# A decoder step with product-key experts on one core: dense stages by groups of token tiles, interleaved with the expert stage

## Chip, cores and metric

One core of one Trainium2 chip. The metric is the device time of one execution in microseconds (us), lower is better. All data is float32; the indices are uint32.

## What is computed

One layer for 1024 prompt tokens and 32 sample tokens (8 sequences of 4), model width 1024. Cut to what matters:

```python
n = rmsnorm(x)                                   # both groups of tokens
q, k, v, u, vc, qm, gates = split(n @ w_in)
a_swa   = window attention of 128 + self (8 q heads, 2 kv heads, sinks, ALiBi)
a_chunk = u * (tril(W_s) @ rmsnorm(gelu(vc)) + b)   # chunks of 128 positions
a_mem   = attention of 4 heads into 256 memory tokens
h = x + sum_j(sigmoid(gates_j + b_j) * (a_j @ w_branch_j)) @ w_out
n2 = rmsnorm(h)
qq = n2 @ w_q                                    # 8 heads, two halves of 128
s1, s2 = scores of the halves against 128 sub-keys; top 16 of each; top 16 of the 256 sums
e = 16 expert numbers per head; g = softmax(scores)
y = rmsnorm(h + sum_e g_e * gelu(n2 . peer_u[e]) * peer_v[e])
```

`peer_u` and `peer_v` hold 16384 rows of 1024 values each. A token needs 8 x 16 = 128 rows of each table, so the two gathers of all tokens move 1107 MB. Caches of window and memory keys and values are returned too.

## The kernel before

The tokens stand in nine tiles: eight of 128 prompt tokens and one of 32 sample tokens. The program has two halves, one after the other.

**Dense half, stage by stage over all 1056 tokens.** First `tile_a` (PE L514): norm, transposition, values, chunk values and the spatial gate, tile by tile, and the memory keys and values. Then `block_b` (PE L565, ACT L939): 13 blocks of 128 features, each from eight matmuls over three thirds of 352 tokens. Then `tile_c` (PE L617, DVE L1235): the two attentions of the prompt, tile by tile, scores of the next tile ahead of the probabilities of this one; then the sample's attentions. Then `unit` (PE L723, ACT L1017, DVE L1306): 24 gate units (8 output blocks x 3 branches), each with eight gate matmuls, four branch matmuls, a sigmoid on ACT and one or two operations on DVE, again in thirds of 352 columns. The merged blocks go to DRAM (`m_scratch`). Every weight is loaded once; the gate weights come through a ring of three slots.

**Expert half, tile by tile.** A tile has 128 slots (8 heads x 16 rows); a batch is four slots, so a tile has 32 batches. Per slot GpSimd gathers a row of `peer_u` and one of `peer_v` for each of the 128 tokens (`rows`, L1645: 0.5 MB each) into rings of two batches. DVE forms the dot product with `n2` (`dot`, L1463), ACT the gelu (`gelu`, L1064), DVE multiplies by the weight (`weigh`, L1472), ACT makes a diagonal matrix of it (`make_diag`, L1068) and PE adds diagonal x row to a sum in PSUM (`add_v`, L816, two matmuls of 512 columns a slot). The sample tile spreads its 32 tokens x 128 slots over the partitions and has eight batches.

While a tile's experts run, the next tile is prepared: `tile_e` (PE L831, ACT L1078, DVE L1491) puts its output projection (`front_h`), second norm, queries (`front_q`), key scores (`front_keys`) and the search for the best keys (`keys_first`, `keys_second`, `pairs_best`, `rows_found`, `experts`) between the batches. In each batch DVE runs two dots, `weigh` of the batch before, two dots:

```python
                for b in range(OPEN):
                    dot(BATCHES * n + b, b, (0, 1))
                    if b:
                        weigh(BATCHES * n + (b - 1), NB * (b - 1), b - 1, weights)
...
                    dot(BATCHES * n + b, b, (2, 3))
```

Each engine runs its own program in order; semaphores tie them. Both halves are written with hardware loops over tiles, pairs of heads and blocks. SP issues all loads and stores but the gathers.

Of the kernel before, what the change touches and what calls it, by code (L numbers as in the profile page):

```python
# [8 lines left out]
ALU = mybir.AluOpType  # L25
ACT = mybir.ActivationFunctionType
AX = mybir.AxisListType
# [11 lines left out]
THIRD = TOKENS // 3  # L39
# [24 lines left out]
NB = 4  # L64
OPEN = 8
PER_PAIR = (SLOTS // NB - OPEN) // PAIRS
BATCHES = SLOTS // NB
GROUPS = P // SAMPLE
assert GROUPS * SAMPLE == SLOTS and GROUPS == PAIRS and OPEN * NB == SAMPLE
PACKED = 16 * (GROUPS - 1 + 2 * GROUPS)  # L70
LAST = BATCHES * PTILES + OPEN - 1
STAGES = 2 + 2 * PAIRS
RESERVED = 6
ARENA = 52640
LOWEST = -3.0e38

FQ, FM, FK, FU = 0, GQ, GQ + MH, GQ + MH + 1
FEATS = FU + CG  # L80


class Steps:


    def __init__(self, eng, sem):
        self.eng, self.sem, self.base, self.n = eng, sem, 0, 0
        self.last = None

    def add(self, ins, signal=None, after=None):  # L90

        if signal is not None:
            self.last = (signal, after)
            return ins.then_inc(signal, 1)
        self.last = None
        self.n += 1
        return ins.then_inc(self.sem, 1)

    def settle(self):

        if self.last:
            assert self.last[1] is not None
            self.eng.wait_ge(*self.last)
        elif not isinstance(self.base, int) or self.base + self.n:
            self.eng.wait_ge(self.sem, self.base + self.n)

    @contextmanager
    def loop(self, first, end, per):

        with self.eng.Fori(first, end) as i:  # L110
            start, outer = self.n, self.base
            self.base, self.last = outer + i * per - first * per, None
            yield i
            assert self.n - start == per, (self.n - start, per)
            self.base, self.last = outer, None
        self.n = start + (end - first) * per


def build(nc, t):

    ctx = ExitStack()
    with ctx:
# [4 lines left out]


        def keep(name, shape, dt=F32):
            return ctx.enter_context(nc.sbuf_tensor(f"{name}_sb", [P, *shape], dt))  # L130

        ident = keep("ident", [P])
        idents = keep("idents", [SAMPLE])
        nothing = keep("nothing", [512], BF16)
        norm1_col, mem_norm_col = keep("norm1_col", [DC]), keep("mem_norm_col", [DC])
        eps = keep("eps", [1])
        stat = keep("stat", [16])
        iota16 = keep("iota16", [K])
        arena = keep("arena", [ARENA])

        class Region:


            def __init__(self, at=0):
                self.at = at

            def take(self, *shape, dt=F32):
                n = int(np.prod(shape)) // (2 if dt == BF16 else 1)
                a = arena[:, self.at:self.at + n]
                self.at += n  # L150
                assert self.at <= ARENA, self.at
                if dt != F32:
                    a = a.bitcast(dt)
                names = "abcd"[:len(shape)]
                if len(shape) > 1:
                    kw = {names[k]: shape[k] for k in range(1, len(shape))}
                    a = a.rearrange(f"p ({' '.join(names)}) -> p {' '.join(names)}", **kw)
                return a

        r = Region()  # L160
        xnT = r.take(DC, PADDED)
        feats_at = r.at
        feats = r.take(FEATS, PADDED)
        spT_at = r.at
        spT = r.take(CG, PADDED)
        v_nat = r.take(TILES, KVW)
        mkT_at = r.at
        mkT = r.take(MH, MEM)
        mv = r.take(MT, MW)
        w_ring_at = r.at  # L170
        w_ring = r.take(NBR, DC + BC, P)
        w_ring_end = r.at
        swa_bias_at = r.at
        swa_bias = r.take(HEADS, 2 * P)
        smp_bias = r.take(KV, P + SAMPLE)
        chunk_g = r.take(CW)
        chunk_b = r.take(CG, P)
        chunk_b_smp = r.take(CG, SAMPLE)
        ws_T = r.take(CG, P)
        ws_T_smp = r.take(CG, SAMPLE)  # L180
        gate_b = r.take(DC * NBR)
        sinks = r.take(HEADS)
        smp_sinks = r.take(KV)
        knat = r.take(2, KVW)
        row = r.take(8, HEADS)
        temps_at = r.at + 504

        a = Region(feats_at)
        w_vvc = a.take(DC, KVW + CW)
        w_mem = a.take(DC, 2 * MW)  # L190
        assert a.at <= feats_at + FEATS * PADDED
        a = Region(temps_at)
        x_t = a.take(D)
        xs = a.take(D)
        squares = a.take(D)
        xn_tile = a.take(DC, P)
        vc_gelu = a.take(CW)
        vc_n = a.take(CW)
        vc_squares = a.take(CW)
        mk_nat = a.take(MT, MW)  # L200

        c = Region(temps_at)
        qs = c.take(FK, P)
        ks = c.take(2 * P)
        vs = c.take(2, KVW)
        sc = c.take(2, HEADS, 2 * P)
        scT = c.take(KV, 2, GQ, P)
        msc = c.take(2, MH, MEM)
        mscT = c.take(MH, MT, P)

        s = Region(w_ring_at)
        kcT = s.take(B, P)
        cv = s.take(B, KVW)
        cache_ring = [s.take(MH * MEM) for _ in range(2)]
        assert s.at <= w_ring_end
        s = Region(temps_at)
        cache_ring += [s.take(MH * MEM) for _ in range(2 * B - RESERVED - 2)]
        smp_sT = s.take(KV, P)
        smp_snT = s.take(KV, P)
        smp_s = s.take(KV, P + SAMPLE)  # L220
        smp_pT = s.take(KV, P)
        smp_pnT = s.take(KV, P)
        smp_m = s.take(MEM)


        q_step, p_step = P + T, P + MH * T
        q_apart = Region(spT_at).take(B * MH * q_step)
        p_apart = [Region(mkT_at).take(B * p_step)]
        assert mkT_at + B * p_step <= w_ring_at
        s = Region(swa_bias_at)  # L230
        p_apart.append(s.take(B * p_step))
        smp_o = s.take(MW)
        assert s.at <= swa_bias_at + HEADS * 2 * P

        d = Region(spT_at)
        sig = d.take(TOKENS)
        prod = d.take(TOKENS)
        merged = d.take(PADDED)
        assert d.at <= w_ring_at

        e = Region(temps_at)
        w_out = e.take(DC, D)
        subT = e.take(2, NK)
        norm2_g, final_g = e.take(D), e.take(D)
        g_next, g_cur = e.take(SLOTS), e.take(SLOTS)
        i_next, i_cur = e.take(SLOTS, dt=U32), e.take(SLOTS, dt=U32)
        e = Region()
        w_q = e.take(DC, PH * 2 * P)
        u_ring = e.take(2, NB, D)
        v_ring = e.take(2, NB, D)  # L250
        m_tile = e.take(DC, P)
        h_next, h_cur = e.take(D), e.take(D)
        n2_next = e.take(D)
        n2_cur = ps[:, 2:4, :].rearrange("p a n -> p (a n)")
        n2T = e.take(DC, P)
        q_nat = e.take(4 * P)
        dump = q_nat.bitcast(BF16)
        y = h_cur
        qT = e.take(4, P)
        rest = e.take(4, NK)  # L260
        sv = e.take(4, K)
        si = e.take(4, K, dt=U32)
        sif = e.take(4, K)
        cand = e.take(2, K * K)
        cand2 = rest.rearrange("p (h k) n -> p h (k n)", h=2)
        cv16 = e.take(2, K)
        ci16 = e.take(2, K, dt=U32)
        hilo = e.take(2, 2, K, dt=U32)
        hilof = e.take(2, 2, K)
        match = cand.rearrange("p h (k a) -> p h k a", k=K)  # L270
        picked = e.take(2, 2, K)
        shifted = e.take(2, K)
        raised = e.take(2, K)
        i_packed, g_packed = e.take(SAMPLE, dt=U32), e.take(SAMPLE)
        stage_open = e.take(OPEN * NB, dt=U32)
        stage_pair = e.take(2, PER_PAIR // 2 * NB, dt=U32)
        act4, gelu4, c4 = e.take(2, NB), e.take(2, NB), e.take(2, NB)
        diag = e.take(2, NB, P)
        norm = e.take(8)
        assert e.at <= temps_at, e.at  # L280


        act_, dve_, pool_ = sem("act_steps"), sem("dve_steps"), sem("pool_steps")
        passed = sem("waits_passed")
        chunk_in, consts_in, cols_in = sem("chunk_in"), sem("consts_in"), sem("cols_in")
        made = sem("made")
        x_in, mean_sq, rstd, scaled, xT_mm, xn_ready, xn_kept = (sem(n) for n in (
# [35 lines left out]
        def cols(n):  # L323

            return bass.ds(n * P, P)
# [1496 lines left out]
```

## Time and profile before

| what | value |
|---|---|
| median of two runs | 3989.86 us (3989.03 to 3990.70) |
| the profiled execution | 3993.17 us, of which its span is 3991.1 us |
| mean granted TensorE clock in the span | 0.943 |
| busy PE / DVE / ACT / POOL | 3446.9 / 2123.5 / 757.1 / 2068.5 us |
| HBM read / written | 1180.89 / 11.34 MB |

The page divides the span into 40 slices and gives the busy share of each engine in tenths. A window row gives the length of a stretch, then for each engine the busy time and in brackets the number of instructions, then the granted clock of TensorE (1.00 is full speed), the mean busy share of the 16 DMA engines (packets overlap a little, so that full engines show up to 1.03) and the bandwidth. PE is the matmul engine, PEld its weight load. An f32 matmul shows as two passes, so two rows or counts. `L822` is line 822 of the kernel.

### The profile page before, as it was taken

To read this page: it belongs to the slowest core of one execution; us is meant where nothing else is said; L and a number is where in the kernel's file an instruction comes from. 1 tells how busy PE (TensorE), PEld (TensorE's weight loads), DVE (VectorE), ACT (ScalarE), POOL (GpSimd) and SP (SyncE) were. 2 spreads that over 40 slices of the span, in tenths; PEclk is the share of its full clock that TensorE was granted. 3 is DMA by queue.
4 is the path that set the end of the run, shared out by engine and by line. 5 is a ranking of instruction groups with operands and counts; after the bars stand their busy time and mean duration, and the time that the engine had idled before them with its cause. 6 is when DMAs were issued, how large, how long until landed. Compare 5 with 4: busy or idle time off the path is not lost.

```text
span 3991.1 us, 36145 instructions
## 1 busy us (share of the span) xinstructions
PE 3446.9 (86%) x9296; PEld 1702.9 (43%) x9308; DVE 2123.5 (53%) x5187; ACT 757.1 (19%) x2004; POOL 2068.5 (52%) x2276
## 2 busy tenths in 40 slices
PE   7899799999878889888888988888888888888886
PEld 4565566666533333333333333333333333333331
DVE  2102801111177675766667576667657656766674
ACT  1101500000022112112112221211221221222111
POOL 1000100000046767777776776776677767767765
PEclk8998989999989989999999999999999999899988
DMA  3111041111189999999999999999999999999988
GB/s 131 51 37 43 0 159 52 37 51 37 53 311 351 408 387 399 409 398 385 409 410 375 402 410 390 390 410 407 374 408 410 399 380 410 386 381 404 409 345 341
DMA packets 334294, 1192.25 MB, mean 299 GB/s; under 512 B 37280, under 2 KB 46336, under 8 KB 333728
## 3 DMA queue, kind: packets, MB, share of 16 engines
q0 software_dynamic: 304128, 1107.43, 70.8%
q1 hardware_dynamic: 30128, 84.36, 5.9%
q8 instruction: 19, 0.31, 0.0%
q14 instruction: 19, 0.16, 0.0%
HBM read 1180.89 MB, written 11.34 MB: 299 GB/s over the span
## 4 chain that ended last, share of the span: by engine, by line
PE 31%; DVE 20%; issue 7%; DMA 6%; POOL 4%; ACT 1%; DVEq 1%; ACTq 0%; POOLq 0%
PE ps L822 24%; DVE arena_sb L1468 9%; DMA arena_sb<-peer_u,arena_sb 5%; PE ps L794 4%; POOL arena_sb L1646 3%; PE ps L777 2%; DVE arena_sb L1411 1%; DVE arena_sb L1416 1%; DVE arena_sb L1380 1%; DVE arena_sb L1368 1%; DVE arena_sb L1370 1%; DVE arena_sb L1365 1%; PE ps L808 1%; ACT arena_sb L1072 1%; DVE arena_sb L1377 1%
## 5 line engine op out<-in xcount | busy, mean ns | idle before, releaser
L822 PE MATMUL ps<-arena_sb 128*128 128x512 f32 (+1 forms) x4224 | 2037.3, 634 | 414.1 <-ACT arena_sb L1072 395.9
L1468 DVE SCALAR_TENSOR_TENSOR arena_sb<-arena_sb,ps 128x1024 f32<-128x1024 f32 x1056 | 1265.2, 1219 | 680.4 <-DMA arena_sb<-peer_u,arena_sb 656.2
L822 PEld LDWEIGHTS ps<-arena_sb 128*128 128x128 f32 (+1 forms) x4224 | 823.8, 200 | 1551.5 <-issue 1000.2
L1646 POOL DMA_INDIRECT arena_sb<-peer_v,arena_sb x1056 | 1005.2, 952 | 424.9 <-issue 292.8
L1646 POOL DMA_INDIRECT arena_sb<-peer_u,arena_sb x1056 | 998.3, 945 | 381.7 <-issue 274.9
L1072 ACT ACTIVATE arena_sb<-ident_sb,arena_sb 128x128 f32<-128x128 f32 x1024 | 326.1, 390 | 899.0 <-DVE arena_sb L1476 888.9
L732 PE MATMUL ps<-arena_sb 128*128 128x352 f32 x1152 | 352.6, 459 | 0.6 <-DVE arena_sb L1296 0.6
L1678 POOL COPY arena_sb<-arena_sb 128x32 uint32<-128x32 uint32 x8 | 1.7, 217 | 630.5 <-DVE arena_sb L1444 630.5
L794 PE MATMUL ps<-arena_sb 128*128 (+1 forms) x576 | 275.7, 605 | 17.9 <-issue 16.7
L732 PEld LDWEIGHTS ps<-arena_sb 128*128 128x128 f32 x1152 | 218.8, 190 | 124.3 <-ACT arena_sb L1023 1.7
L571 PE MATMUL ps<-arena_sb 128*128 128x352 f32 x624 | 184.8, 459 | 0.8 <-DVE arena_sb L1182 0.8
L734 PE MATMUL ps<-arena_sb 128*128 128x352 f32 x576 | 182.2, 459 | 0.0
L1317 DVE TENSOR_TENSOR arena_sb<-ps,arena_sb 128x352 f32<-128x352 f32 x48 | 25.2, 525 | 293.9 <-ACT arena_sb L1023 293.9
L794 PEld LDWEIGHTS ps<-arena_sb 128*128 128x128 f32 x576 | 111.8, 195 | 159.2 <-issue 159.2
L1066 ACT ACTIVATE arena_sb<-arena_sb 128x4 f32<-128x4 f32 x264 | 53.7, 204 | 653.6 <-DVE arena_sb L1468 653.5
L571 PEld LDWEIGHTS ps<-arena_sb 128*128 128x128 f32 x624 | 118.5, 190 | 66.9 <-issue 1.0
L734 PEld LDWEIGHTS ps<-arena_sb 128*128 128x128 f32 x576 | 109.4, 190 | 61.0
L1023 ACT ACTIVATE arena_sb<-ps,arena_sb 128x352 f32<-128x352 f32 x72 | 39.9, 554 | 476.0 <-PE ps L734 476.0
L777 PE MATMUL ps<-arena_sb 128*128 128x512 f32 x256 | 114.8, 591 | 0.0
L1365 DVE MAX8 arena_sb<-ps 128x8 f32<-128x128 f32 x144 | 32.1, 286 | 151.2 <-PE ps L808 150.8
L1191 DVE TENSOR_TENSOR arena_sb<-arena_sb x4 | 5.0, 1258 | 182.1 <-ACT arena_sb L943 182.1
L1314 DVE TENSOR_TENSOR arena_sb<-ps,arena_sb 128x352 f32<-128x352 f32 x24 | 12.6, 525 | 167.2 <-ACT arena_sb L1023 117.5
(213 smaller groups left out, 2131.5 us busy)
## 6 DMA issues: line engine op xcount, KB each, us to landing
arena_sb<-w_d SPq DMA_DIRECT2D x24, 768.0 KB, 4.3
arena_sb<-peer_u,arena_sb POOLq DMA_INDIRECT x1056, 7.9
arena_sb<-peer_v,arena_sb POOLq DMA_INDIRECT x1056, 8.0
arena_sb<-x SPq DMA_DIRECT2D x18, 512.0 KB, 6.1
arena_sb<-w_q SPq DMA_DIRECT2D x4, 2048.0 KB, 17.7
arena_sb<-w_b SPq DMA_DIRECT2D x13, 512.0 KB, 3.3
m_scratch<-arena_sb SPq DMA_DIRECT2D x8, 576.0 KB, 3.8
arena_sb<-w_mem SPq DMA_DIRECT2D x1, 4096.0 KB, 12.8
```

The lines of the kernel that those rows point to most:

```text
L571: last = mm(ps[:, 5 + th, 0:THIRD], w_ring[:, slot, c, :], xnT[:, c, th * THIRD:(th + 1) * THIRD], start=c == 0, stop=c == DC - 1)
L732: mm(ps[:, th, 0:THIRD], w_ring[:, j, c, :], xnT[:, c, part], start=c == 0, stop=c == DC - 1)
L734: last = mm(ps[:, 3 + th, 0:THIRD], w_ring[:, j, DC + c, :], branch[:, c, part], start=c == 0, stop=c == BC - 1)
L777: last = mm(h_ps[:, half, :], m_tile[:, c, :], w_out[:, c, half * 512:(half + 1) * 512], start=c == 0, stop=c == DC - 1)
L794: last = mm(ps[:, 6:7, :], n2T[:, c, :], w_q[:, c:c + 1, bass.ds(p * 4 * P, 4 * P)], start=c == 0, stop=c == DC - 1)
L808: last = mm(ps[:, 6, k * NK:(k + 1) * NK], qT[:, k, :], subT[:, k % 2, :], start=True, stop=True)
L822: last = mm(ps[0:M, half, :], diag[:, b % 2, j, 0:M], v_ring[:, b % 2, j, half * 512:(half + 1) * 512], start=False, stop=False, skip_grou ...
L1066: A.add(fn(gelu4[:, b % 2, :], act4[:, b % 2, :], ACT.Gelu), gelus)
L1072: A.add(fn(diag[:, b % 2, j, 0:M], (ident if M == P else idents)[:, :], ACT.Copy, scale=c4[:, b % 2, j:j + 1]), diags)
L1365: V.add(v.max(sv[:, k, 0:8], s4[:, k, :]))
L1468: V.add(v.scalar_tensor_tensor(u, u, 1.0, n2_cur, ALU.mult, ALU.mult, accum_out=act4[:, b % 2, j:j + 1]), dots, 4 * batch + (j + 1))
L1646: g.indirect_dma_start(ring, None, t[table], bass.IndirectOffsetOnAxis(index, 0)).then_inc(s, 16)
```

## The change

The dense half is no longer run for all tokens at once. The tiles form four groups, (0), (1, 2), (3, 4, 5), (6, 7, 8). The dense work of the first group and the first pair of heads of tile 0 come first. Then the experts of the tiles run, and into the steps (batches) of one group the dense units of the next group are put, a list written by `build_steps` from a table of costs: group 1 into the 32 steps of tile 0, group 2 into the 64 of tiles 1 and 2, group 3 into the 96 of tiles 3 to 5. The last steps of a group hold no units. Tiles 6, 7 and the sample tile hold only the key search.

With it go these: all weights are loaded once per group, through one ring of two slots (`weight_loads`; a slot is four blocks, two gate units, a half of the output projection or four queries); queries are computed transposed for a whole group, stored to DRAM and loaded per tile and pair of heads; h goes through DRAM too; sigmoid becomes tanh with halved arguments; the dense units share five PSUM banks in turn; in tile 0 two of four v rows of a batch, and in tiles 1 to 5 one of four, are added by DVE instead of PE; gathers read their indices in place, without staging copies; all loops are written out.

```diff
+GROUP_TILES = ((0,), (1, 2), (3, 4, 5), (6, 7, 8))
+VECTOR_SLOTS = ((0, 2), (0,), (0,), ())
+def build_steps():
+    steps = []
+    units = with_first_keys(0)
+    at = units.index(("experts", 0, 0)) + 1
+    steps += [(None, [u]) for u in units[:at]]
+    left = units[at:]
+    for g, tiles in enumerate(GROUP_TILES):
+        spread = with_first_keys(g + 1) if g + 1 < NG else []
...
+            for b in range(mine):
+                n += 1
+                while spread and done < total * n / (batches - 4):
+                    done += COST[spread[0][0]]
+                    units[b].append(spread.pop(0))
+                steps.append((BATCHES * t + b, units[b]))
...
@@ the same lines end the programs of SP, PE, ACT and DVE @@
+            for n, units in STEPS:
+                if n is not None:
+                    expert(n)
+                for u in units:
+                    if u[0] in DO:
+                        DO[u[0]](*u[1:])
@@ PE @@
+            def gate(g, i, j):
+                k, W = NBR * i + j, tokens(g)
+                wait_w(("d", g, k // 2))
...
+                pe.wait_ge(*free("gate", g, i, j))
+                for c in range(DC):
+                    last = mm(bank("gate", g, i, j)[:, 0:W], w[:, c, :], xnT[:, c, 0:W], start=c == 0, stop=c == DC - 1)
+                last.then_inc(f_mm, 1)
+                pe.wait_ge(*free("proj", g, i, j))
+                branch = (FQ, FU, FM)[j]
+                for c in range(BC):
+                    last = mm(bank("proj", g, i, j)[:, 0:W], w[:, DC + c, :], feats[:, branch + c, 0:W], start=c == 0, stop=c == BC - 1)
+                last.then_inc(f_mm, 1)
...
+            def expert(n):
...
+                n -= 1
...
+                    pe.wait_ge(v_in[n % 2][j], 16 * (n // 2 + 1))
+                    pe.wait_ge(diags, TENSOR_ROWS[NB * n + j + 1])
+                    for half in range(2):
+                        last = mm(ps[0:M, half, :], diag[:, n % 2, j, 0:M], v_ring[:, n % 2, j, half * 512:(half + 1) * 512],
+                                  start=opens, stop=closes)
+                    last.then_inc(v_mm, 1)
@@ ACT @@
+            def expert(n):
...
+                    act.wait_ge(c4_ready, n)
...
+                    for j in range(NB):
+                        if j not in on_vector(x):
+                            A.add(fn(diag[:, (n - 1) % 2, j, 0:M], (ident if M == P else idents)[:, :], ACT.Copy,
+                                     scale=c4[:, (n - 1) % 2, j:j + 1]), diags, TENSOR_ROWS[NB * (n - 1) + j + 1])
...
+                    act.wait_ge(dots, NB * (n + 1))
+                    A.add(fn(gelu4[:, n % 2, :], act4[:, n % 2, :], ACT.Gelu), gelus, n + 1)
@@ DVE @@
+            def gate(g, i, j):
...
+                dve.wait_ge(*gone("gate", g, i, j))
+                dve.wait_ge(f_mm, upto("proj", g, i, j))
+                a = bank("proj", g, i, j)[:, 0:W]
+                if j == 0:
+                    V.add(v.scalar_tensor_tensor(merged[:, i, 0:W], sig[:, k % 2, 0:W], 1.0, a, ALU.add, ALU.mult), *left("proj", g, i, j))
+                else:
+                    V.settle()
+                    V.add(v.scalar_tensor_tensor(prod[:, 0:W], sig[:, k % 2, 0:W], 1.0, a, ALU.add, ALU.mult), *left("proj", g, i, j))
+                    V.settle()
+                    ins = v.tensor_tensor(merged[:, i, 0:W], merged[:, i, 0:W], prod[:, 0:W], ALU.add)
...
+            def expert(n):
...
+                if n < TOTAL:
+                    dot(n, (0, 1))
+                if n:
+                    weigh(n - 1)
...
+                dot(n, (2, 3))
```

## Rows read from the trace of the kernel before

**Rows 1.** Page, part 2: busy tenths of PE and DMA in 40 slices

```profile
PE   7899799999878889888888988888888888888886
...
DMA  3111041111189999999999999999999999999988
```

**Rows 2.** Windows: length; busy PE, PEld, DVE, ACT, POOL; clock; DMA share; GB/s

```profile
0.00:1130.00 1130.00, 1033.42 (x3770) 666.08 (x3773) 230.77 (x379) 166.13 (x419) 48.89 (x84) 0.95 0.18 64
562.00:1083.00 521.00, 520.95 (x1750) 332.09 (x1750) 61.92 (x118) 40.64 (x72) 0.00 (x0) 1.00 0.13 48
1260.00:1360.00 100.00, 83.20 (x188) 36.22 (x187) 71.01 (x203) 21.38 (x59) 74.43 (x81) 0.91 1.03 410
2189.50:2530.90 341.40, 291.30 (x669) 126.65 (x669) 225.11 (x566) 71.10 (x191) 245.64 (x267) 0.95 1.01 398
3558.40:3893.00 334.60, 289.05 (x666) 125.46 (x665) 218.11 (x552) 69.50 (x186) 233.60 (x253) 0.94 0.98 385
3893.00:3991.00 98.00, 65.66 (x134) 14.70 (x133) 46.64 (x87) 16.03 (x49) 56.73 (x61) 0.87 0.87 342
```

**Rows 3.** Page head and DMA view: queues (packets, MB, share), issues (KB each, us)

```profile
span 3991.1 us, 36145 instructions
...
q0 software_dynamic: 304128, 1107.43, 70.8%
...
q8 instruction: 19, 0.31, 0.0%
...
arena_sb<-w_d SPq DMA_DIRECT2D x24, 768.0 KB, 4.3
arena_sb<-peer_u,arena_sb POOLq DMA_INDIRECT x1056, 7.9
...
arena_sb<-w_q SPq DMA_DIRECT2D x4, 2048.0 KB, 17.7
arena_sb<-w_b SPq DMA_DIRECT2D x13, 512.0 KB, 3.3
...
arena_sb<-w_vvc SPq DMA_DIRECT2D x1, 2560.0 KB, 9.6
```

**Rows 4.** Chain that ended last: start, length, what; two runs of 16 passes

```profile
1839.11 8.83 PE ps L822 x16
...
1852.24 6.87 PE ps L822 x16
```

**Rows 5.** Timeline of one batch, 1836 to 1840 us: start, length, what, idle

```profile
1836.08 1.22 DVE L1468 SCALAR_TENSOR_TENSOR arena_sb<-arena_sb,ps 128x1024 f32<-128x1024 f32 x1
...
1837.23 1.22 DVE L1468 SCALAR_TENSOR_TENSOR arena_sb<-arena_sb,ps 128x1024 f32<-128x1024 f32 x1
...
1838.37 0.16 DVE L1476 TENSOR_TENSOR arena_sb<-arena_sb 128x4 f32<-128x4 f32 x1
...
1838.66 1.28 ACT L1072 ACTIVATE arena_sb<-ident_sb,arena_sb 128x128 f32<-128x128 f32 x4 [7.47 <-DVE arena_sb L1476]
...
1839.11 1.24 PE L822 MATMUL ps<-arena_sb 128*128 128x512 f32 x2 [3.98 <-ACT arena_sb L1072]
```

**Rows 6.** Windows (columns as in rows 2): PE's idle stretch and what follows

```profile
1835.00:1839.10 4.10, 0.13 (x1) 0.00 (x0) 3.83 (x9) 0.44 (x2) 3.19 (x4) 1.00 0.97 311
1840.00:1843.40 3.40, 3.40 (x5) 1.33 (x4) 3.40 (x7) 0.20 (x1) 1.87 (x2) 0.50 0.97 365
```

**Rows 7.** Lines: count, busy us and mean ns of one, idle before

```profile
L1317 DVE TENSOR_TENSOR arena_sb<-ps,arena_sb 128x352 f32<-128x352 f32 x48 | 25.2, 525 | 293.9 <-ACT arena_sb L1023 293.9
...
L943 ACT ACTIVATE arena_sb<-ps 128x352 f32 x39 | 18.1, 464 | 168.0 <-PE ps L571 168.0
...
L959 ACT ACTIVATE arena_sb<-arena_sb 128x256 f32<-128x256 f32 (+1 forms) x64 | 30.7, 482 | 16.3 <-DVE arena_sb L1211 16.2
L1040 ACT ACT_TABLE_LOAD x18 | 23.1, 1283 | 0.3
...
L1206 DVE TENSOR_REDUCE arena_sb<-arena_sb 128x8 f32<-128x2048 f32 x7 | 16.0, 2287 | 0.2
```

## What the change should do to the time, before it was run

> **What bounds the kernel now.** I read the page's 40 slices first, then stretches by windows, then the chain and the timeline of one batch. The slices show two halves [rows 1]. In the first eleven PE is busy and the DMA engines are nearly idle; from the twelfth on it is the other way round: the DMA engines are full. The windows put the border at 1130 us [rows 2]: before it 64 GB/s, after it about 400. In the dense half PE is the bound. The gate stage has 1750 matmul passes, nearly all of 352 columns, in 521 us at clock 1.00, with no idle time [rows 2]. In the expert half the gathers are the bound: undisturbed they run at 410 GB/s and a DMA share of 1.03. A batch is 8 gathers of 128 rows of 4 KB, 4.19 MB, so 10.24 us; a whole tile of 32 batches takes 341.4 us, or 334.6 us where no next tile is prepared [rows 2]. The 1107 MB of gathers need 2701 us at that rate [rows 3], and nothing below that is possible. So the dense half hides nothing, and the change can win at most its 1130 us less a first group's share. The question is what the expert stage becomes when dense work sits in it.
>
> **What is removed.** Dense work ahead of the first gather, except for the first tile. That lead-in is worked out with 0.84 ns for a column of a pass (6.87 us for 16 passes of 512 columns [rows 4], two passes to an f32 matmul): loads and first norm 19, blocks, values and chunk 41, memory keys and values 35, attention 26, 24 gate units 76 (6.3 for two, the refill of a slot, not PE's 5.3), output and second norm 22, twelve queries and the first key pair 36; sum 255, and 3 to the first rows. **258 us instead of 1130**: 872 us saved.
>
> **What is added to DMA.** Each group loads its weights again: w_b 13 x 512 KB, w_vvc 2560, w_d 24 x 768, w_q 4 x 2048 KB [rows 3] and w_out, 4096 KB by its shape, are 40.9 MB, 100 us of DMA for each of three groups. Queries, h, x and caches add an estimated 116 us in all (some 47 MB by their shapes, part of it in 512-byte pieces). The stretches where dense work runs (tile 0; 1 and 2; 3 to 5) thus have floors of 328 + 100 + 22 = 450, 655 + 100 + 35 = 790 and 983 + 100 + 59 = 1142 us.
>
> **What is added to PE's order.** This decides. Every engine runs the same list: the batch's expert work, then the dense units put into that step. In step n DVE does two dots, weighs batch n-1, adds the vector rows, does two more dots, then its units. PE's v matmuls of a step wait for that weighing and for ACT's diagonals. A gate unit ends on DVE (it waits for PE's projection). So DVE cannot begin the next step's dots until PE's last unit of this step is done, and PE then has nothing to do until DVE and ACT have come round. Before, the dense stage had its own stretch and PE had no such gap. The price of one round is in the timeline [rows 5]: first dot at 1836.08, weighing 1838.37, diagonals 1838.66, PE 1839.11: 3.0 us. Ahead of it stand DVE's two gate instructions, 0.525 us each at 352 columns [rows 7], and the last pass draining: 4.1 to 4.4 us a step. There is more: that same idle, 3.98 us before 1839.11, is followed by a stretch at half clock, 1.2 instead of 2.4 GHz [rows 6]; the 16 passes begun there took 8.83 us against 6.87 [rows 4]. I take 1.8 us for it. Units that end on ACT (blocks, queries) cost less: copy 0.46, diagonal 0.39 and waits, 1.2 us, no clock loss.
>
> Prices of a unit on PE, for 256, 384 and 288 columns: block or query 16 passes, 3.4, 5.2, 3.9 us; gate with projection 24 passes, 5.2, 7.7, 5.8; v row 1.72 (two, three and three rows a batch on PE, the rest go to DVE, which has room: 225 of 341 us busy in a tile [rows 2], and one or two adds of some 1.2 a batch). Attention: DVE's tail over the scores an estimated 4.7 (one of its maxima is 2.29 [rows 7]), ACT's table load 1.28 and twelve exponentials 0.48 apiece [rows 7], DVE's two divisions an estimated 4.1, and in the same steps DVE's own dots and key search (some 14 a pair: 225 us less 128 dots of 1.22 and the moves, over four pairs [rows 2, 5]); about 17, 20 and 14 us for the three steps of a tile.
>
> Summed by stretch, in us, for the three groups (steps 0-31, 32-95, 96-191):
> - load, norm and transposition of x: 34, 25, 45
> - blocks and values: 69, 130, 141 (the last the DMA floor of 12 steps with 7 MB of weights)
> - chunk norm and spatial gate: 22, 55, 71
> - attention: 67, 155, 114; sample attention: 210 (14 steps; the caches come through two slots)
> - gates: 24 x 5.2 + 11 steps x (3.4 + 5.9) = 227; 24 x 7.7 + 20 x (5.2 + 6.2) = 413; 24 x 5.8 + 24 x (5.2 + 6.0) + 3 x 10.2 = 438
> - output and second norm: 59, 113, 148
> - queries: 89, 160, 185
> - four steps without units: 38 each.
>
> That is 605, 1089 and 1390, **3084 us against DMA floors of 2382**. Tiles 6 and 7 hold no dense work: 2 x 334.6; the sample tile 98 [rows 2]. 258 + 3084 + 669 + 98 = 4109, and with the 2 us that lie around the span (3993.2 against 3991.1) **about 4110 us**, 3% above the profiled run's 3993 (which is 3 us above the median). The gain of 872 goes into the longer expert stage.
>
> Bounds of what the trace doesn't show. Attention, norms and sample chains (1145 of the 3084) I have only as sums of rows; from below they cost their DMA floors, about 740, from above my sum and a sixth, 1330. The half clock costs from 0 to 1.8 us in 55 gate and 11 output steps, 0 to 119 us; I take 1.8, since the row's idle of 3.98 us is the nearest to these. Lead-in: 225 to 300.
>
> Weight loads share the engines with gathers. Before, a query weight part of 2 MB landed in 17.7 us among three others [rows 3]; a gate load is 1.57 MB for two units, 10 to 15 us of PE besides the v rows, so even 17.7 us is covered there. The Trainium skill (DMA: Bandwidth & Descriptors, Queues, rings and completion order) says that a DMA engine goes round the queues it has work for, a packet at a time. By that a load gets about half, 7.7 us by 410 GB/s, and the sum stays; if it stood behind the gathers instead, each would be late by some 8 us and the sum would be nearer that of rival 3.
>
> **Rivals.**
> 1. *The stalls are absorbed* (faster). Place: gate and attention steps. The rings hold two batches, so DMA works on while PE waits; if DVE's dots of the next batch were done early, a step would cost the larger of PE work and gathers. All absorbed gives 4110 - 702 = 3408; half, 3760. It decides from 197 of the 702 us on. For it: DMA is full in every steady window, so data is there. Against: program order puts the gate ahead of the next dots, and no ring changes that.
> 2. *No clock loss* (within 2%). The dense steps are busier than those of before, and the clock may hold: 4110 - 119 = 3991. For it: the gate stage at 1.00 throughout. Against it are [rows 6].
> 3. *Weights or code come late* (slower still). All loops are gone, so the program is fetched once through: by the trace's 36145 instructions some 140 blocks of 256, where 19 packets of the instruction queue stand now [rows 3]. If 40 of PE's waited a gather's 7.9 us [rows 3], 4110 + 316 = 4426. The Trainium skill (Runtime: NRT & Kernel Launch, Instruction fetch mechanics) says that the sequencer fetches the next page while it runs the current one, and that a taken branch breaks this; by it the sum stays, and the straight code is the better case. No row shows it.
>
> **How the numbers follow.** Forecast, 4073 to 4370: 0.46. Rival 2 and what lies around it, 3913 to 4073: 0.28. Rival 1: 0.20, of which a third at 3850 to 3913. Rival 3: 0.06, above 4370. 3850 to 4370 leaves out 0.13 below and 0.06 above. Two per cent, about what a measurement of this kernel can tell, is 80 us: faster than 3913 0.20, same 0.28, slower than 4073 0.52.
>
> **What would show it.** First gather near 255 us. In the steps with gate units PE idles some 4 us a step, released by ACT's diagonals, and the DMA share falls to 0.6 or 0.7; with half-clock stretches behind it. Tile 6's first dot near 3340 us, from there 10.3 to 10.5 us a batch. A share near 1 in tiles 1 to 5 would prove rival 1; PE waiting for w_ring or for nothing the profile shows, rival 3. I would be wrong above all if DVE reaches the next weighing before PE ends its units.

## The result, and the profile after

The changed kernel takes **4235.12 us** (median of two runs, 4234.12 to 4236.12) against 3989.86 before: 1.0615 of the time, 95% interval 1.0569 to 1.066. The forecast was 4110, in a range up to 4370: the direction came out as forecast, and the loss is about twice the forecast one (245 us for 120). The profiled execution has a span of 4234.4 us. Of the four executions of the version with fillers below, one took 12993 us for a reason that is not known; its figures are those of the other three.

The page's slices first (PE's busy tenths, the granted clock, the DMA engines), to be set beside [rows 1]:

```profile
PE   5858687769867878889687688777788867777776
...
PEclk8979898889978888899898778989889989999899
DMA  4677678798866677789998799888889999999998
```

The two halves are gone, as the change means it: the first gather starts at 278 us. But over the first three quarters nothing is full for long. PE stands mostly at 6 to 8 tenths, its clock is below full in most slices, and DMA dips to 6 and 7 where the gate units of the first two groups lie, to 8 in those of the third.

Stretches of the changed kernel, by windows (columns as in [rows 2]). The lines are the lead-in, two pieces of it, the gate steps of the first group (ten of its eleven) and of the second, two pieces of one of the latter, the gate steps of the third group, and tiles 6 and 7:

```profile
0.00:285.00 285.00, 206.10 (x1274) 169.03 (x1275) 54.62 (x174) 47.05 (x112) 6.68 (x11) 0.87 0.57 200
61.00:75.00 14.00, 0.01 (x1) 0.04 (x1) 1.50 (x6) 8.35 (x13) 0.00 (x0) 0.57 0.64 239
75.00:120.00 45.00, 37.49 (x96) 18.98 (x96) 8.38 (x20) 3.45 (x5) 0.00 (x0) 0.79 0.15 55
493.00:709.00 216.00, 177.72 (x660) 128.18 (x659) 115.11 (x244) 26.04 (x61) 83.38 (x82) 0.90 0.80 280
1311.00:1740.00 429.00, 342.70 (x841) 173.31 (x839) 183.46 (x393) 50.85 (x120) 161.35 (x161) 0.86 0.70 244
1435.80:1439.60 3.80, 0.04 (x1) 0.00 (x0) 3.40 (x7) 0.48 (x2) 0.54 (x1) 0.84 0.00 0
1439.70:1447.80 8.10, 8.10 (x13) 3.55 (x14) 7.89 (x36) 0.61 (x3) 4.49 (x6) 0.66 0.67 206
2611.00:3053.00 442.00, 336.75 (x951) 191.39 (x950) 235.11 (x525) 59.27 (x149) 223.36 (x223) 0.89 0.86 313
3424.00:3772.00 348.00, 258.09 (x566) 109.84 (x565) 270.16 (x752) 70.64 (x185) 270.20 (x255) 0.91 1.01 393
3772.00:4132.00 360.00, 264.61 (x547) 105.79 (x546) 225.62 (x556) 62.51 (x177) 281.94 (x257) 0.91 1.00 377
```

In the gate step the sixth line is the gap: for 3.8 us PE does nothing, and DMA neither, since nobody empties the rings (POOL waits 8.97 us for a dot before its next issue). The seventh is what follows: a granted clock of 0.66 in the mean, so partly the half level. One round of that step as the timeline has it (start, length, engine, line, what, idle before and who ended it):

```profile
1433.10 2.74 PE L973 MATMUL ps<-feats_sb,w_ring_sb 128*128 128x384 f32 x8
...
1435.95 0.55 DVE L1437 SCALAR_TENSOR_TENSOR area_sb<-area_sb,ps 128x384 f32<-128x384 f32 x1 [13.93 <-PE ps L973]
1436.42 1.22 DVE L1556 SCALAR_TENSOR_TENSOR u_ring_sb<-u_ring_sb,n_cur_sb 128x1024 f32<-128x1024 f32 x1
...
1438.92 0.16 DVE L1566 TENSOR_TENSOR c_sb<-gelu_sb,g_all_sb 128x4 f32<-128x4 f32 x1
...
1439.12 0.98 ACT L1234 ACTIVATE diag_sb<-ident_sb,c_sb 128x128 f32<-128x128 f32 x3 [5.24 <-DVE c_sb L1566]
...
1439.66 8.16 PE L1033 MATMUL ps<-v_ring_sb,diag_sb 128*128 128x512 f32 x12 [3.82 <-ACT diag_sb L1234]
```

DVE waits 13.93 us for PE's projection (L973), does the gate product, two dots, the weighing; ACT makes diagonals; PE starts its vector rows after 3.82 us of idle time, and its 12 passes take 8.16 us. The same 12 passes take 5.31 us at full clock (a run below), so the half clock costs 2.85 us here.

PE's waits (us, times, longest), over the span, and then in the gate steps of the second and of the third group alone:

```profile
PE ps L1033 <- ACT diag_sb L1234: 672.3, 226, 9.4
PE ps L1033 <- DMA v_ring_sb<-peer_v,i_all_sb: 91.5, 60, 8.3
...
PE ps L1033 <- ACT diag_sb L1234: 79.0, 19, 5.8
...
PE ps L1033 <- ACT diag_sb L1234: 98.6, 25, 5.6
```

That is 4.16 and 3.94 us a wait; the ten gate steps of the first group have 38.3 us, 3.83 each.

From first dot to first dot, in us, with two versions from the experiments below (early weighing, and that with n2_cur in PSUM as well):

| stretch | forecast | changed | early weighing | and n2_cur in PSUM |
|---|---|---|---|---|
| up to the first dot | 258 | 284.8 | 286.8 | 284.5 |
| tile 0 | 605 | 645.1 | 572.5 | 570.5 |
| tiles 1, 2 | 1089 | 1123.9 | 951.4 | 938.5 |
| tiles 3 to 5 | 1390 | 1370.0 | 1202.0 | 1201.5 |
| tiles 6, 7 | 669 | 708.7 | 721.2 | 677.0 |
| sample tile, to the end | 98 | 101.8 | 104.3 | 100.6 |

### The profile page after: what moved, and what is told of

Same layout as the page of the kernel before. It is cut to its first block, busy times and chain, and to the rows that moved or that the text cites. A ratio compares the mean times of both kernels' runs of the same rounds, so it can differ in the third digit from the quotient of the medians.

```text
span 4234.4 us, 32049 instructions
## 1 busy us (share of the span) xinstructions
PE 3224.1 (76%) x9618; PEld 1738.3 (41%) x9618; DVE 2423.9 (57%) x5615; ACT 740.8 (17%) x1901; POOL 2306.1 (54%) x2118
## 4 chain that ended last, share of the span: by engine, by line
PE 47%; DVE 19%; POOL 14%; DMA 9%; issue 7%; ACT 3%; SPq 0%; DVEq 0%; ACTq 0%; POOLq 0%
PE ps L1033 21%; DVE u_ring_sb L1556 8%; PE ps L968 8%; POOL u_ring_sb L1645 7%; POOL v_ring_sb L1654 7%; PE ps L973 4%; PE ps L734 3%; PE ps L983 3%; PE ps L1004 3%; DMA v_ring_sb<-peer_v,i_all_sb 2%; DMA u_ring_sb<-peer_u,i_all_sb 2%; PE ps L751 1%; DMA qT_sb<-m_scratch 1%; ACT diag_sb L1234 1%; DVE h_buf_sb L1570 1%
## 5 line engine op out<-in xcount | busy, mean ns | idle before, releaser
L1033 PE MATMUL ps<-v_ring_sb,diag_sb 128*128 128x512 f32 (+1 forms) x3328 | 1816.9, 702 | 805.0 <-ACT diag_sb L1234 672.3
L1645 POOL DMA_INDIRECT u_ring_sb<-peer_u,i_all_sb x1024 | 1117.4, 1091 | 1274.0 <-DVE u_ring_sb L1556 724.7
L1556 DVE SCALAR_TENSOR_TENSOR u_ring_sb<-u_ring_sb,n_cur_sb 128x1024 f32<-128x1024 f32 x1056 | 1261.3, 1221 | 402.1 <-DMA u_ring_sb<-peer_u,i_all_sb 358.3
L1033 PEld LDWEIGHTS ps<-v_ring_sb,diag_sb 128*128 128x128 f32 (+1 forms) x3328 | 708.9, 222 | 1844.6 <-issue 1505.9
L1654 POOL DMA_INDIRECT v_ring_sb<-peer_v,i_all_sb x1024 | 1122.6, 1096 | 606.0 <-PE ps L1033 337.7
L1234 ACT ACTIVATE diag_sb<-ident_sb,c_sb 128x128 f32<-128x128 f32 x800 | 260.8, 391 | 1161.7 <-DVE c_sb L1566 1152.8
L968 PE MATMUL ps<-xnT_sb,w_ring_sb 128*128 128x128 f32 (+3 forms) x1536 | 359.3, 387 | 5.9 <-DMA w_ring_sb<-w_d 5.9
L1570 DVE SCALAR_TENSOR_TENSOR h_buf_sb<-v_ring_sb,c_sb,h_buf_sb 128x1024 f32<-128x1024 f32 x224 | 287.8, 1285 | 49.7 <-DMA v_ring_sb<-peer_v,i_all_sb 24.4
L968 PEld LDWEIGHTS ps<-xnT_sb,w_ring_sb 128*128 128x128 f32 x1536 | 263.2, 190 | 103.7 <-issue 23.7
L1004 PE MATMUL ps<-xnT_sb,w_ring_sb 128*128 128x128 f32 (+3 forms) x1024 | 243.0, 397 | 6.7 <-DMA w_ring_sb<-w_q 4.8
L1004 PEld LDWEIGHTS ps<-xnT_sb,w_ring_sb 128*128 128x128 f32 x1024 | 181.9, 200 | 71.5 <-issue 16.9
L734 PE MATMUL ps<-xnT_sb,w_ring_sb 128*128 128x128 f32 (+3 forms) x832 | 197.3, 398 | 8.8 <-DMA w_ring_sb<-w_b 6.1
L973 PE MATMUL ps<-feats_sb,w_ring_sb 128*128 128x128 f32 (+3 forms) x768 | 187.0, 386 | 0.0
L734 PEld LDWEIGHTS ps<-xnT_sb,w_ring_sb 128*128 128x128 f32 x832 | 147.2, 200 | 59.6 <-issue 12.5
L973 PEld LDWEIGHTS ps<-feats_sb,w_ring_sb 128*128 128x128 f32 x768 | 132.8, 190 | 40.5
```

Of the source, the lines that this page charges most:

```text
L734: last = mm(bank("block", g, n)[:, 0:W], w[:, c, :], xnT[:, c, 0:W], start=c == 0, stop=c == DC - 1)
L968: last = mm(bank("gate", g, i, j)[:, 0:W], w[:, c, :], xnT[:, c, 0:W], start=c == 0, stop=c == DC - 1)
L973: last = mm(bank("proj", g, i, j)[:, 0:W], w[:, DC + c, :], feats[:, branch + c, 0:W], start=c == 0, stop=c == BC - 1)
L1004: last = mm(bank("query", g, n)[:, 0:W], w[:, c, n % 4 * P:(n % 4 + 1) * P], xnT[:, c, 0:W], start=c == 0, stop=c == DC - 1)
L1033: last = mm(ps[0:M, half, :], diag[:, n % 2, j, 0:M], v_ring[:, n % 2, j, half * 512:(half + 1) * 512], start=opens, stop=closes)
L1234: A.add(fn(diag[:, (n - 1) % 2, j, 0:M], (ident if M == P else idents)[:, :], ACT.Copy, scale=c4[:, (n - 1) % 2, j:j + 1]), diags, TENSOR_ ...
```

## The experiments

**Break the round (early weighing).** In a step, DVE weighs its own batch right behind that batch's dots, and ACT makes gelu and diagonals at once; the vector rows on PE stay where they were, a step later, and find their diagonals ready.

```diff
 # DVE, expert(n)
-    if n:
-        weigh(n - 1)                 # c4 and the vector rows on DVE
+    if n:
+        add_rows(n - 1)              # only the vector rows on DVE
...
     dot(n, (2, 3))
+    weigh(n)                         # c4 of this batch
 # ACT, expert(n)
-    act.wait_ge(c4_ready, n)         # diagonals of batch n - 1, then gelu of n
+    A.add(fn(gelu4[:, n % 2, :], act4[:, n % 2, :], ACT.Gelu), gelus, n + 1)
+    act.wait_ge(c4_ready, n + 1)     # diagonals of batch n
+    if n >= 2:
+        act.wait_ge(v_mm, TENSOR_ROWS[NB * (n - 1)])
...
```

> Edit: the weighing of batch n and ACT's gelu and diagonals for it move from step n+1, behind DVE's last unit of step n, into step n, ahead of its units; nothing else changes. Theory (lockstep): in a gate step PE stands idle 3.8 to 4.4 us from its last projection pass to the diagonals and then runs its next 12 passes at half clock (8.16 us instead of 5.2 where I looked). Both should go, in some 66 gate and output steps, and 1 us in some 40 block and query steps: 66 x 5.9 + 40 = about 430 us less, unless DMA takes over as the bound. Floors by DMA were 450, 790 and 1142 us for the three groups. I expect 3780 to 3900 us, and gate steps of 13 to 14 us instead of 17 (288 columns). Rival (weights or gathers come late, the order is not the cause): gate steps stay at 17 to 20 us and the total above 4150 us. Rival (attention and norm chains are the larger loss): gates fall, but the total stays above 3950 us.

Measured: 3838.1 us, 0.9631 of the kernel before (0.9606 to 0.9655); 397 us less than the change as it was made. The three gate stretches fall from 216, 429 and 442 us to 163, 304 and 338, the output stretches by some 55 us in all. Tiles 6 and 7, which hold no dense units, lose 12 us. The waits, and the same place in a gate step:

```profile
PE ps L1033 <- DMA v_ring_sb<-peer_v,i_all_sb: 326.0, 187, 7.5
...
PE ps L1033 <- ACT diag_sb L1243: 36.4, 9, 7.4
```

```profile
1342.51 0.16 DVE L1565 TENSOR_TENSOR c_sb<-gelu_sb,g_all_sb 128x4 f32<-128x4 f32 x1 [0.27 <-ACT gelu_sb L1236]
...
1342.70 0.98 ACT L1243 ACTIVATE diag_sb<-ident_sb,c_sb 128x128 f32<-128x128 f32 x3 [0.23 <-DVE c_sb L1565]
...
1344.08 2.74 PE L973 MATMUL ps<-feats_sb,w_ring_sb 128*128 128x384 f32 x8
1346.66 5.31 PE L1033 MATMUL ps<-v_ring_sb,diag_sb 128*128 128x512 f32 x12
```

The diagonals are there before the projection ends, PE goes on without a gap, and its 12 rows take 5.31 us. PE's wait for diagonals falls by 636 us. Of that 235 come back as waits for gathers, which are now what is late next, and some 140 as other waits, so that PE's idle time falls by 262 us. Its busy time falls as well, from 3224 to 3090 us for the same 9618 passes, since they run faster. The two together are the 396 us between the profiled spans. The round is the cause.

**The half clock alone (fillers).** PE multiplies by zeros in the gap, so that it isn't idle when the rows come.

```diff
 # PE, expert(n), ahead of the vector rows
+    if n in GATED and batch_in_tile(n):
+        for k in range(4):
+            mm(ps[0:4, k % 2, :], zeros[:, :], norm2_g[:, 0:512], start=False, stop=False)
```

> Edit: in a step behind one with gate units, PE runs four matmuls of 512 columns by a zero matrix into the open sum ahead of the vector rows (they add zero); they should take 3.4 us at full clock, inside the idle time of 3.8 to 4.4 us. Nothing else changes. Theory (half clock behind the idle): the rows behind then run at full clock, 1.8 to 3 us less in each of 57 gate steps: 100 to 170 us less, 4065 to 4135. Rival (the half clock costs nothing on the path, or the idle is not what lowers it): 4230 us or more, since the fillers can only delay the rows.

Measured: 4153.8 us (1.0404, 1.0378 to 1.0429), 81 us less. The gate stretches fall by 17, 40 and 31 us, 88 in the 54 steps that a filler can help: 1.6 us a step. A filler that runs late delays the rows, so the half clock may have cost somewhat more. The granted clock of the gate steps rises to 0.98 in the second group and in the third (0.86 and 0.89 in the change as it was made):

```profile
1297.90:1687.20 389.30, 366.66 (x988) 169.06 (x987) 183.41 (x393) 50.85 (x120) 171.46 (x161) 0.98 0.76 268
2558.20:2969.20 411.00, 379.08 (x1139) 192.06 (x1138) 235.41 (x526) 59.27 (x149) 235.75 (x221) 0.98 0.91 335
```

A pass of the rows (lines view: busy, mean ns, idle before) takes less in the mean, the changed kernel first:

```profile
L1033 PE MATMUL ps<-v_ring_sb,diag_sb 128*128 128x512 f32 (+1 forms) x3328 | 1816.9, 702 | 805.0 <-ACT diag_sb L1234 672.3 <-DMA v_ring_sb<-peer_v,i_all_sb 91.5 <-DVE h_buf_sb L1577 32.8
L1038 PE MATMUL ps<-v_ring_sb,diag_sb 128*128 128x512 f32 (+1 forms) x3328 | 1731.5, 674 | 620.7 <-ACT diag_sb L1239 475.0 <-DMA v_ring_sb<-peer_v,i_all_sb 103.4 <-DVE h_buf_sb L1582 33.3
```

So work that computes nothing makes the kernel 2% faster. Of the 397 us, the clock has some 81 by this run, and 134 by the fall of PE's busy time in the run before, which takes in the steps without gate units as well; the rest is the idle time itself.

**Are the weights late?** Each gate load leaves out all but 128 of its 1536 columns; every instruction of PE, ACT and DVE stays.

```diff
-    send(w_part(what, 0, 2, (DC + BC) * P), t["w_d"][2 * k:2 * k + 2].rearrange("n p c m -> p n (c m)"), here)
+    send(w_part(what, 0, 2, (DC + BC) * P)[:, :, 0:P],
+         t["w_d"][2 * k:2 * k + 2].rearrange("n p c m -> p n (c m)")[:, :, 0:P], here)
```

> Leaves out most of the gate weights: each gate load brings 128 of the 1536 columns, the rest of the slot keeps old values, so the gates are computed with wrong weights; PE, ACT and DVE run the same instructions. 36 loads of 1.57 MB fall to 0.13 MB. Theory (lockstep): the loads are covered by PE's work, so the time falls by 0 to 25 us (4210 to 4235). Rival (weights come late, or take DMA time that the gathers lack): gate stretches shorten by the 1.44 MB that each load no longer moves, 3.5 us by 410 GB/s, 36 x 3.5 = 127 us or more: 4110 us or less.

Measured: 4238.08 us, nothing gained from 69 MB less (48 loads less 1.44 MB each, 36 of them behind the lead-in, 52 MB). The gate stretches stay at 216, 429 and 446 us. Only the lead-in gets shorter, by 8 us, and tiles 3 to 5 take 6 us more. That rival is out for the change as it stands.

**Key search, one unit to a step.** The list of key units of tiles 6, 7 and 8 is laid out at five steps to a pair.

```diff
-    units[late + k * room // len(ks)].append(u)      # two DVE units in some steps
+    one.setdefault(max(0, 5 * i + min(k, 6) - 2 + (k == 0)), []).append(u)
```

> Edit: in the last group (tiles 6, 7 and the sample tile) the key search is laid out one DVE unit to a step, five steps to a pair, instead of two to a step in places; nothing else changes. Theory: steps of 14 to 16 us there are DVE's 5 us of dots and 9 us of two key units against 10.24 us of gathers. Tiles 6 and 7 took 709 us; 64 batches of 10.24 are 655. I expect 670 to 685 us for the two, so 4195 to 4212 in all. Rival (those steps are long for another reason, for instance table loads on ACT or late gathers): 4225 to 4240 us.

Measured: 4240.74 us (1.0612 to 1.0648), tiles 6 and 7 706.6 us instead of 708.7. My theory fell; probably a long step is taken up by the two batches in the rings, which no run shows. What these tiles wait for showed in POOL's lines (count, busy, mean ns, idle before), here of the changed kernel from 3424 to 4132 us and of the kernel before from 3200 to 3892 us, the same two tiles:

```profile
L1645 POOL DMA_INDIRECT u_ring_sb<-peer_u,i_all_sb x253 | 277.4, 1096 | 77.1 <-issue 77.1
L1654 POOL DMA_INDIRECT v_ring_sb<-peer_v,i_all_sb x256 | 271.8, 1062 | 78.0 <-issue 70.4 <-PE ps L1033 7.6
```

```profile
L1646 POOL DMA_INDIRECT arena_sb<-peer_v,arena_sb x254 | 242.8, 956 | 106.1 <-issue 71.1 <-PE ps L822 32.6 <-DVE arena_sb L1468 2.4
L1646 POOL DMA_INDIRECT arena_sb<-peer_u,arena_sb x253 | 239.4, 946 | 100.0 <-issue 66.5 <-DMA arena_sb<-arena_sb 10.4 <-POOL arena_sb L1694 10.4
```

In the changed kernel POOL waits for nearly nothing but its own 0.30 us between issues: it has become the pace, 8 x (1.08 + 0.30) = 11.0 us a batch against 10.24 of the gathers. Before, 8 x 1.25 = 10.0 left it some slack. The DMA share doesn't tell the two apart: it reads 1.01 and 1.00 in the windows of tiles 6 and 7, at 393 and 377 GB/s against the 410 of an undisturbed stretch. Why an issue takes longer shows in the timeline, changed kernel first, then the kernel before:

```profile
3916.85 2.72 POOL L1645 DMA_INDIRECT u_ring_sb<-peer_u,i_all_sb  x1 [0.30 <-issue]
...
3916.40 1.20 DVE L1556 SCALAR_TENSOR_TENSOR u_ring_sb<-u_ring_sb,n_cur_sb 128x1024 f32<-128x1024 f32 x1
...
3917.54 1.21 DVE L1556 SCALAR_TENSOR_TENSOR u_ring_sb<-u_ring_sb,n_cur_sb 128x1024 f32<-128x1024 f32 x1
```

```profile
2299.97 1.21 DVE L1468 SCALAR_TENSOR_TENSOR arena_sb<-arena_sb,ps 128x1024 f32<-128x1024 f32 x1
2300.14 0.94 POOL L1646 DMA_INDIRECT arena_sb<-peer_u,arena_sb  x1 [0.30 <-issue]
```

An issue that begins early in a dot of DVE doesn't go on until the dots are through, two of them here: it ends 0.81 us after the second. In tiles 6 and 7 issues that begin with 0.6 us or more of a dot still to come take 1.85 us in the mean (51 of them); in the kernel before 118 such issues take 0.94. The dot is the same instruction, but for one operand: n2_cur lies in PSUM before (line 254 there) and in SBUF after (line 374), which leaves two more banks to the dense units.

**n2_cur back in PSUM, and its control.** Two banks for n2_cur leave three for the dense units, and three need the exponentials of a tile ahead of the mixing of the tile before. The control has the three banks and that order alone.

```diff
-FBANKS = 5
+FBANKS = 3
-        out += [("mix", prompt[n - 1])]            # then exps
+        out += [("exps", t)]                       # then mix
 # and, not in the control:
-n2_cur = keep("n2_cur", D)
+n2_cur = ps[:, 5:7, :].rearrange("p a n -> p (a n)")
```

> The control to the run with n2_cur in PSUM: three banks for the dense units and the same order of exponentials and mixing, n2_cur in SBUF as in the changed kernel. A gate step holds two or four banks, which ACT and DVE free within 1 us each. Theory: 0 to 40 us slower than the changed kernel (4235 to 4275), all of it in steps with three units, and tiles 6 and 7 at 709 us. Rival (five banks let PE run ahead by much): over 60 us slower.

> Edit: the dots' second operand n2_cur goes from SBUF, where the changed kernel has it, to two PSUM banks, where the kernel before has it (ps 2:4); the dense units get three banks instead of five, and the exponentials of a tile come ahead of the mixing of the tile before, which three banks need. To be compared with the run that has the three banks alone. Theory: in tiles 6 and 7 POOL never waits (no gap above 0.35 us), so its issues set the pace: 8 of 1.06 to 1.10 us and 0.30 between them are 10.9 to 11.2 us a batch, the 10.9 and 11.25 measured. An issue that begins inside a dot of DVE ends 0.80 us after the dot, whichever gather it is; in the kernel before it takes 0.94 us inside a dot as outside. With n2_cur in PSUM the issue should take 0.94 again and a batch 10.2 to 10.8 us: tiles 6 and 7 690 us instead of 709, POOL's mean 0.95. Rival (issues wait for descriptors' room or for code): the mean stays at 1.08 and the tiles at 709.

Measured: the control 4234.31 us (1.0588 to 1.0623), the same as the change; n2_cur in PSUM 4179.5 us (1.0444 to 1.048), 55 less. Tiles 6 and 7 take 706.9 in the control and 678.7 us; the profiled spans differ by 48, 28 of them in these two tiles. POOL in them, control and then PSUM:

```profile
L1646 POOL DMA_INDIRECT u_ring_sb<-peer_u,i_all_sb x253 | 275.9, 1091 | 77.2 <-issue 77.2
L1655 POOL DMA_INDIRECT v_ring_sb<-peer_v,i_all_sb x256 | 271.7, 1061 | 78.7 <-issue 70.7 <-PE ps L1034 7.9
```

```profile
L1656 POOL DMA_INDIRECT v_ring_sb<-peer_v,i_all_sb x256 | 243.3, 951 | 115.0 <-issue 67.5 <-PE ps L1035 47.5
L1647 POOL DMA_INDIRECT u_ring_sb<-peer_u,i_all_sb x250 | 236.9, 948 | 78.4 <-issue 73.8 <-DVE u_ring_sb L1558 4.6
```

The issue is back at 0.95 us, and POOL waits for PE again. The placement of one operand costs about 50 us. The Trainium skill (SBUF — State Buffer, Who interferes with whom) says that a VectorE instruction with two inputs in SBUF contends with a GpSimd instruction that reads SBUF, and that such contention is an exclusive lock on the port pair that the two engines share. By that rule the issues, which read their indices from SBUF, should be held up by the dots of the changed kernel and not by those of before; the traces agree, 1.08 against 0.95 us in the mean.

**Both together.** The two edits above in one kernel.

> Edit: the early weighing (3838 us) and n2_cur in PSUM with three banks together. Theory: with the early weighing POOL is the pace over more of the span (tiles 6 and 7 took 721 us); freed of the dots it issues a batch in 8 x 1.24 = 9.9 us, under the 10.24 of the gathers. Tiles 6 and 7 at 690, the steps of the four empty and the block and query stretches some 2 to 5 per cent shorter: 3760 to 3810 us, if three banks cost nothing. Rival (three banks bind once PE no longer idles): 3838 or more.

Measured: **3778.41 us**, 0.9464 of the kernel before (0.9447 to 0.9481). This is the version that beats both kernels, by 211 and 457 us. Tiles 6 and 7 come to 677.0 us; by the control above three banks cost nothing.

**More rows on DVE.** `VECTOR_SLOTS = ((0, 2), (0, 2), (0, 2), ())` on the early weighing; then `((0, 2), (0, 2), (0,), ())` on both edits.

> Edit: the early weighing, and DVE takes two of a batch's four vector rows in groups 1 and 2 as well, where it took one. Theory: in the early weighing's gate steps PE is the bound again (15.2 us a step for 14.4 us of passes in the second group), so a row of 1.72 us less on PE shortens 47 gate steps and some 9 output steps: 70 to 95 us less, 3740 to 3770. Rival (the vector row's two SBUF operands hold up POOL's issues, and DVE's own time grows by 1.3 us a step): no gain, 3830 to 3870.

Measured: 3865.47 us (0.9668 to 0.9707), 27 slower than without. The second group gains (951 to 923 us), the third loses (1202 to 1237).

> Edit: the early weighing and n2_cur in PSUM (3778 us), and DVE takes two vector rows of a batch in the second group (tiles 1 and 2) as well. With two rows everywhere the second group fell from 951 to 923 us, its gate steps from 15.2 to 14.4 us, while the third rose from 1202 to 1237. Theory (PE bounds the gate steps of 384 columns, POOL is freed of the dots): the second group falls by 15 to 30 us from 938, the rest stays: 3750 to 3765. Rival (the second row's two SBUF operands cost POOL as much as PE gains): 3775 or more.

Measured: 3777.72 us (0.9454 to 0.9486), no change. The gate steps of the second group fall from 304 to 286 us, its output and query steps rise from 86 to 93 and from 142 to 153. Both rivals had the times right. The reason that they gave is shown in part. A vector row does hold up POOL as the dot did: in tiles 1 and 2 of this run 51 issues began with 0.6 us or more of such an add (L1574) still to come, and they took 1.72 us in the mean, nearly all of them ending 0.81 us after the add. But the mean of all issues in these tiles is 1.07 us against 1.04 without the second row, which is some 0.2 us a batch; what the rest of the loss is was not tried apart.

**What bounds the better version.** Small gate loads once more, on top of both edits.

> Leaves out most of the gate weights, as the run before (128 of 1536 columns of each load; the gates are wrong, the instructions the same), on top of the early weighing with n2_cur in PSUM. Asks what bounds the gate steps once PE no longer waits a round for DVE. If PE's passes do (14.4 us of passes at full clock in a step of 15.2 in the second group): no change, 3765 to 3780 us. If DMA does (4.19 MB of gathers and 0.8 to 1.9 MB of weights and other loads a step): the 36 loads give back up to 3.5 us each, 3650 to 3700 us.

Measured: 3725.6 us, 53 less; by the profiled spans 47: 7 in the lead-in, 4 and 6 in the first two groups, 31 in the third, whose gate steps fall from 337 to 309 us (the second group's from 304 to 297). Windows inside the third group's gate steps, with full loads and with small ones:

```profile
2400.00:2700.00 300.00, 265.33 (x795) 151.42 (x796) 204.81 (x442) 48.98 (x125) 200.42 (x190) 0.95 1.02 401
```

```profile
2400.00:2700.00 300.00, 283.65 (x835) 155.67 (x833) 211.02 (x438) 48.91 (x131) 214.90 (x205) 0.98 1.01 392
```

DMA is full there, so a weight load, free in the change as it was made, now costs. At 384 columns, where the loads give back 7 us, PE is mostly the bound; at 288, where they give back 28, it is mostly DMA. The expectation's all-or-nothing was too coarse.

## Why the prediction was right, and where it was wrong

**The mechanism.** "DVE cannot begin the next step's dots until PE's last unit of this step is done": shown. The gap was put at 4.1 to 4.4 us and is 3.8 to 4.2; the half clock was put at 1.8 us a step, and the fillers gave back 1.6. The gate stretches were forecast at 227, 413 and 438 us and came to 216, 429 and 442, 1087 for 1078. It was right to price a round from one gap of the kernel before [rows 5, 6] and to multiply by the steps. That the total agrees within 1% is in part luck: the first group's 216 are ten steps with 23 of its 24 units, where 227 were for eleven. DMA's share in the gate steps is 0.80, 0.70 and 0.86, somewhat above the 0.6 to 0.7 named.

**Rival 1** (stalls absorbed) didn't occur, for the reason given, that program order puts the gate ahead of the next dots. Its other half, that dots done early would absorb them, held when the order was changed: 3838 and 3778 us, near the 3760 that it gave for half of them. **Rival 2** (no clock loss) is out: the clock is 0.90, 0.86 and 0.89 in the gate steps against 1.00 in [rows 2], and the fillers show what that costs. **Rival 3**: weights are out by the small loads. For code, the instruction queue q8 grew from 19 packets [rows 3] to 80, and in the gate steps of the second and third group all waits of PE are for ACT's diagonals, but for one of 6 us each for DVE; it was not tried by itself.

**Where the other 125 us are.** The mechanism held, and the sizes didn't: the step that failed is the sum, which was too small at four terms (tiles 6 and 7, the lead-in, tile 0, tiles 1 and 2), 142 us in all, and too large at one.

- *"Tiles 6 and 7 hold no dense work: 2 x 334.6"*: 708.7 instead of 669, 40 us. Of these, 23 are my reading: the window of 334.6 us in [rows 2] began 13 us behind that tile's first dot, and from first dot to first dot the two tiles took 345.0 and 347.6 us before, 692.6. The other 16 are new: an operand moved from PSUM to SBUF, which the sum had at nothing. This was in the diff, and I costed the moves between engines and queues but not the moves between memories. By the control the lock costs 28 us in these tiles and some 20 elsewhere, so without it they would have taken less than before.
- *The lead-in*: 285 for 258. Loads, blocks, values and chunk took 60, as summed; but between the chunk's end at 60 us and the first score at 120 lie 60 us, for which I had 35. The windows show it: from 61 to 75 us PE does nothing. ACT first waits until 64.6 us for the load of the memory tokens, which is issued at 54 us and stands ahead of the chunk's norm in the list, and then ACT, and DVE after it, go through the norms of the memory and of the chunk. From 75 to 120 us PE works at a mean clock of 0.79.
- *Tile 0*: 645 for 605. The steps up to the attention are 17 us over (142 for 125), output 17 and the empty steps 11; the gate steps are 11 under. *Tiles 1 and 2*: 1124 for 1089, with 14 in attention, 16 in the gates, 13 in the empty steps.
- *Tiles 3 to 5*: 1370 for 1390. Attention is 24 over, sample attention 36 under. The terms given only as sums of rows were off by about a fifth either way and nearly cancelled, which is luck. (The prediction has these terms at 1145 us; its own list gives 1118. This moves its upper bound by some 30 us and not the forecast.)

The four steps without units at each group's end were put at 38 us and took 49, 51 and 46: I had let them begin with full rings, but the query steps ahead of them leave the rings drained. The trace shows it by a full DMA in these steps (a share of 1.03, 1.03 and 1.00) and by waits for gathers, 20.1 us of DVE's in the second group's.

## What to carry to other kernels

Before work of two kinds is put into one step, write the round down: which engine's last instruction of a step holds up which engine's first one of the next. Where that chain passes through three engines, do the middle of it (here a product of 128 x 4 and three diagonals) a step early, before the units that it waits behind; it adds no work and was worth 397 us here. And when a tensor changes memory in a diff, ask who else reads that memory at that time.

## What the runs showed of the hardware

- A gather's issue on POOL takes 0.94 us and 0.30 to the next, so eight of them take 9.9 us, 3% under the 10.24 that their bytes take. POOL is one small delay away from being the bound, and held up by DVE's dots it was (11.0 us).
- Issues that began with 0.6 us or more of a dot or a vector row still to come, both of its tensors in SBUF, ended 0.81 us after it, nearly all of them. With one tensor of the dot in PSUM they took 0.94 us as elsewhere.
- Four matmuls by zero in a gap of some 4 us raised the granted clock of the gate steps from 0.86 and 0.89 to 0.98 and made the kernel 81 us shorter.
- 52 MB fewer weights behind the lead-in gave nothing where DMA had idle time in every gate step, and some 40 us where it had little or none.
